# A hybrid decoder layer with routed experts: the second block's rows gathered before they are normed, and normed in place

## The diff under test

The second block's gather reads `p_rows` instead of `x1_rows` and no longer waits for the five stores; that wait moves into the loop, before the third block's gather. The table product carries four more columns, the norm values of the second block's slots. From them VectorE makes the second block's scale `RS1` and shift columns `S51`. TensorE transposes `S51` in the fifth tile of the first block and makes four shift products in the sixth. VectorE norms `XG` in place after the last quarter of `R`, before it splits the first tile of expert weights.

```diff
-        TB = sb("TB", [TT, 2 * NT, 4 * NB1 + 4], F32R, O_M + 24576 + 5120)
+        TB = sb("TB", [TT, 2 * NT, 4 * NB1 + 8], F32R, O_M + 24576 + 5120)
...
             pool.wait_ge(b_tx, 4)
-            pool.wait_ge(s_x1w, 16 * (5 + NT))
-            gather(1, b_xg)
+            gather(1, p_rows)
             with pool.Fori(1, MAXB) as j:
                 with pool.If(j < last):
                     pool.wait_ge(b_tx, 4 * j + 4)
                     passed(pool)
-                    gather(j + 1, b_xg)
+                    pool.wait_ge(s_x1w, 16 * (5 + NT))
+                    passed(pool)
+                    gather(j + 1, x1_rows)
...
+            act.wait_ge(s_t5, 4)
+            act.activation(L50[:, :], BANK[0:5, 3, 0:128], ACT.Copy).then_inc(s_l5, 1)
             for i in range(2):
                 bhi(i, 0, 1)
...
-            tt(TB[:, :, 4 * NB1:4 * NB1 + 4].rearrange("p (c i) k -> p c i k", c=2), ONE[:, :, 0:1].rearrange("p (c i) k -> p c i k", c=2).to_broadcast([TT, 2, NT, 4]),
-               RS4[:, :, :].bitcast(F32).unsqueeze(1).to_broadcast([TT, 2, NT, 4]), ALU.mult)
+            for m in range(2):
+                tt(TB[:, :, 4 * NB1 + 4 * m:4 * NB1 + 4 * m + 4].rearrange("p (c i) k -> p c i k", c=2),
+                   ONE[:, :, m:m + 1].rearrange("p (c i) k -> p c i k", c=2).to_broadcast([TT, 2, NT, 4]),
+                   RS4[:, :, :].bitcast(F32).unsqueeze(1).to_broadcast([TT, 2, NT, 4]), ALU.mult)
...
+            def normed(g, rs, bank, made):
                 x = XG[:, :].rearrange("p (a k) -> p k a", k=KC)[:, 4 * g:4 * g + 4, :]
-                dve.wait_ge(s_q, 2 + g + 1)
-                dve.scalar_tensor_tensor(x, x, RS0[:, 0:1], BANK[:, Q0_BANK[g], :].rearrange("p (k a) -> p k a", k=4), ALU.mult, ALU.add).then_inc(s_x1, 1)
+                dve.wait_ge(s_q, made)
+                dve.scalar_tensor_tensor(x, x, rs[:, 0:1], BANK[:, bank, :].rearrange("p (k a) -> p k a", k=4), ALU.mult, ALU.add).then_inc(s_x1, 1)
...
             dve.sem_inc(r_idx, 1)
+            done(dve.tensor_copy(RS1[:, :], own1[:, 0:1]))
+            done(tt(RS1[:, :], RS1[:, :], own1[:, 1:2], ALU.add))
+            dve.tensor_copy(S51[:, 0:2], own1[:, 2:4])
+            dve.tensor_copy(S51[:, 3:5], S5[:, 3:5].bitcast(F32))
+            dve.tensor_copy(S51[:, 2:3], own1[:, 2:3]).then_inc(s_c5, 1)
             dve.wait_ge(s_x1w, 16 * 5)
...
             for q in range(EARLY_X1, 4 * NT):
                 x1_quarter(q)
+            dve.wait_ge(b_xg, 16)
+            for g in range(4):
+                normed(g, RS1, q_bank(4 * NT + g), 4 * NT + 4 + g + 1)
             for i in range(2):
                 blo(i, 0, 1)
...
+                elif isinstance(j, int) and j == 1:
+                    pe.wait_ge(s_x1, 4 * NT + 4 + g + 1)
...
+                        if i == 4 and c == 0:
+                            pe.wait_ge(b_xh, 4)
+                            pe.wait_ge(s_c5, 3)
+                            pe.transpose(BANK[0:5, 3, 0:128], S51[:, :].bitcast(F32), IDENT[:, :]).then_inc(s_t5, 1)
+                        if i == 5:
+                            pe.wait_ge(s_l5, 4)
+                            pe.wait_ge(s_x1, 4 * NT + c + 1)
+                            own_shift(c, q_bank(4 * NT + c))
```

More of the change, by code:

```diff
@@ L414, in build @@
         L50 = sb("L50", [5, 128], F32R, rt[0] + 2208)
+        S51 = sb("S51", [128, 5], F32R, rt[0] + 3008)
+        RS1 = sb("RS1", [128, 1], F32, rt[0] + 3040)
         S5 = sb("S5", [128, 5], F32R, rt[0] + 2720)
@@ L709, in _, with gather @@
             last_quarter = pool.to_reg(4 * T - 1)
-            def gather(j, landed):
+            def gather(j, rows):
                 pool.tensor_copy(TIXC[:, :], TIX[:, bass.ds(j, 1)]).then_inc(b_ix, 1)
@@ L715, in gather @@
                 passed(pool)
-                gather_rows(x1_rows, landed)
+                gather_rows(rows, b_xg)
             def gather_rows(rows, landed):
@@ L1508, in first_tokens @@
             def first_tokens(g):
+                normed(g, RS0, Q0_BANK[g], 2 + g + 1)
+            def normed(g, rs, bank, made):
                 x = XG[:, :].rearrange("p (a k) -> p k a", k=KC)[:, 4 * g:4 * g + 4, :]
-                dve.wait_ge(s_q, 2 + g + 1)
-                dve.scalar_tensor_tensor(x, x, RS0[:, 0:1], BANK[:, Q0_BANK[g], :].rearrange("p (k a) -> p k a", k=4), ALU.mult, ALU.add).then_inc(s_x1, 1)
+                dve.wait_ge(s_q, made)
+                dve.scalar_tensor_tensor(x, x, rs[:, 0:1], BANK[:, bank, :].rearrange("p (k a) -> p k a", k=4), ALU.mult, ALU.add).then_inc(s_x1, 1)
             dve.wait_ge(r_tabm, 1)
             tab = BANK[:, 2, 0:4 * NB1].rearrange("p (k j) -> p k j", k=4)
-            own = BANK[:, 2, 4 * NB1:4 * NB1 + 4]
+            own, own1 = (BANK[:, 2, 4 * NB1 + 4 * m:4 * NB1 + 4 * m + 4] for m in range(2))
             ts(TIXC[:, :], tab[:, 0, 0:1], ROW_SKIP, LIM[:, 0:1], ALU.add, ALU.min).then_inc(r_tix, 1)
@@ L1948, in shift_turned, with own_shift @@
                 return pe.transpose(BANK[0:5, 7, col:col + TT], C5[:, i, :].bitcast(F32), IDENT[0:TT, 0:TT])
+            def own_shift(g, bank):
+                own = GB5[:, :].rearrange("r (a k) -> r k a", k=KC)[:, 4 * g:4 * g + 4, :]
+                pe.matmul(BANK[:, bank, :], L50[:, :], own, start=True, stop=True).then_inc(s_q, 1)
             def shift_quarter(q):
@@ L1982, in _ @@
                 for i in range(NT):
-                    ins = pe.matmul(BANK[:, 2, 0:4 * NB1 + 4], OH[:, c, i, :], TB[:, NT * c + i, :],
+                    ins = pe.matmul(BANK[:, 2, 0:4 * NB1 + 8], OH[:, c, i, :], TB[:, NT * c + i, :],
                                     start=(c == 0 and i == 0), stop=(c == 1 and i == NT - 1))
@@ L1989, in _ @@
             for g in range(4):
-                own = GB5[:, :].rearrange("r (a k) -> r k a", k=KC)[:, 4 * g:4 * g + 4, :]
-                pe.matmul(BANK[:, Q0_BANK[g], :], L50[:, :], own, start=True, stop=True).then_inc(s_q, 1)
+                own_shift(g, Q0_BANK[g])
             for q in range(2, EARLY_X1):
```

## What the kernel has to compute

```python
x = layer_norm(ALPHA * x + mix, ln1_g[l], ln1_b[l])
ffn = hier_moe(x, ...)
x = layer_norm(ALPHA * x + ffn, ln2_g[l], ln2_b[l])

def hier_moe(x, w_group, b_group, w_router, b_router, w_gate, w_up, w_down):
    xf = x.reshape(-1, D_MODEL)
    ...   # one group of four by g_logits, two of its four experts by e_logits, gates by softmax
    h = jax.nn.silu(jnp.einsum('td,edf->tef', xf, w_gate)) * jnp.einsum('td,edf->tef', xf, w_up)
    y = jnp.einsum('tef,te,efd->td', h, gate.astype(h.dtype), w_down)
```

## Where the time went without the edit

| | us |
|---|---|
| median of 3 runs | 1530.6 |
| lowest, highest | 1524.56, 1534.94 |
| the profiled execution | 1520.81 |
| its span | 1519.0 |

### One profiled run, no edit

How to read it: one execution, slowest core, us unless ns; L and a number is a source line. 1 busy time by engine, 2 the same in 40 slices (tenths; PEclk the granted TensorE clock), 3 DMA queues, 4 the chain that set the end, 5 groups by cost and what they waited for, 6 DMA issues and landing times.

```text
span 1519.0 us, 24101 instructions
## 1 busy us (share of the span) xinstructions
PE 1463.9 (96%) x9374; PEld 1290.0 (85%) x9374; DVE 975.9 (64%) x1219; ACT 748.7 (49%) x869; POOL 190.6 (13%) x99
## 2 busy tenths in 40 slices
PE   8999999999999999999997799999999999999995
PEld 7998898889999999999997358888888888888782
DVE  4234524445777687621223738888888888888786
ACT  4234323334434433411110037778778888777774
POOL 0000000000000000224341001221112212222130
PEclk9999999999999999999999689999999999999998
DMA  8221231122223122534424599999999999999997
GB/s 278 102 86 56 84 112 60 56 84 99 89 81 110 58 93 94 166 133 154 140 84 183 159 379 373 383 392 384 390 380 382 385 384 392 387 385 400 357 289 229
DMA packets 89749, 335.36 MB, mean 221 GB/s; under 512 B 12086, under 2 KB 18790, under 8 KB 60874
## 3 DMA queue, kind: packets, MB, share of 16 engines
q1 hardware_dynamic: 84202, 315.54, 55.8%
q0 software_dynamic: 5472, 18.74, 4.9%
HBM read 313.56 MB, written 40.73 MB: 233 GB/s over the span
## 4 chain that ended last, share of the span: by engine, by line
PE 87%; DVE 6%; DMA 4%; issue 1%; ACT 1%; POOL 0%; DVEq 0%; SPq 0%; POOLq 0%; ACTq 0%
PE BANK L1672 14%; PE BANK L1673 13%; PE BANK L1674 13%; PE BANK L2027 7%; PE BANK L2029 7%; PE BANK L2028 7%; PE BANK L2066 4%; PE BANK L2064 4%; PE BANK L2065 4%; PE BANK L2011 2%; PE BANK L1734 2%; DMA RAWB<-in_w_up 2%; PE BANK L1757 2%; PE BANK L1813 1%; PE BANK L1690 1%
## 5 line engine op out<-in xcount | busy, mean ns | idle before, releaser
L1672 PE MATMUL BANK<-XH,HI 128*128 128x260 f32 x1746 | 504.5, 289 | 1.8 <-DVE RT L1367 1.0
L1542 DVE TENSOR_TENSOR LOB<-RAWB,HIB 128x2048 fp32r<-128x2048 f32 x196 | 448.9, 2292 | 86.4 <-ACT HIB L980 85.4
L1673 PE MATMUL BANK<-XL,HI 128*128 128x260 f32 x1746 | 494.0, 283 | 0.0
L1674 PE MATMUL BANK<-XH,LO 128*128 128x260 f32 x1746 | 493.5, 283 | 0.0
L980 ACT ACTIVATE HIB<-RAWB 128x2048 fp32r<-128x2048 f32 x196 | 376.4, 1920 | 118.9 <-PE BANK L2029 70.5
L1672 PEld LDWEIGHTS BANK<-XH,HI 128*128 128x128 f32 x1746 | 329.8, 189 | 18.2 <-issue 17.5
L1674 PEld LDWEIGHTS BANK<-XH,LO 128*128 128x128 f32 x1746 | 329.8, 189 | 0.0
L1673 PEld LDWEIGHTS BANK<-XL,HI 128*128 128x128 f32 x1746 | 329.7, 189 | 0.0
L2027 PE MATMUL BANK<-HIB,XGH 128*128 128x512 f32 x512 | 203.0, 396 | 4.7 <-issue 3.0
L2029 PE MATMUL BANK<-LOB,XGH 128*128 128x512 f32 x512 | 201.0, 393 | 0.0
L2028 PE MATMUL BANK<-HIB,XGL 128*128 128x512 f32 x512 | 200.8, 392 | 0.0
(11 more groups left out here) (349 smaller groups left out, 1577.9 us busy)
## 6 DMA issues: line engine op xcount, KB each, us to landing
RAWB<-in_w_down SPq DMA_DIRECT2D x68, 1024.0 KB, 11.1
RAWB<-in_w_gate SPq DMA_DIRECT2D x67, 1024.0 KB, 10.4
RAWB<-in_w_up SPq DMA_DIRECT2D x67, 1024.0 KB, 10.8
RAW<-in_w_in SPq DMA_DIRECT2D x39, 1024.0 KB, 5.0
RAW<-in_w_out SPq DMA_DIRECT2D x16, 1024.0 KB, 5.5
Y<-in_xT SPq DMA_DIRECT2D x8, 520.0 KB, 9.1
RT<-in_xT SPq DMA_DIRECT2D x16, 260.0 KB, 5.2
x_rows<-R SPq DMA_DIRECT2D x5, 832.0 KB
```

The costliest lines, as they stand in the source:

```text
L1542: dve.tensor_tensor(LOB[:, s, :], RAWB[:, r, :], HIB[:, s, :].bitcast(F32), ALU.subtract).then_inc(b_lo[s], 1)
L1672: pe.matmul(bank, hw[:, c, :], h, start=(c == 0), stop=False)
L1673: pe.matmul(bank, hw[:, c, :], l, start=False, stop=False)
L1674: ins = pe.matmul(bank, lw[:, c, :], h, start=False, stop=(c == KC - 1))
```

## Expected

TensorE was taken as the limit behind the first-to-second-block junction. Terms 2.3 + 0.4 + 0.9 - 2.0 gave 1.6 us slower, the clock 1.5 to 2 us back: 1530 us, 8 in 10 between 1523 and 1536.

## On the chip

Change in run time: -0.36%.

The changed kernel took 1521.2 us (median of 20 runs, 1518.7 to 1536.7). The kernel before took 1524.1 us (20 runs, 1521.2 to 1534.9). The ratio is 0.9964, with an interval of 0.9946 to 0.9981. Beside the later experiments the same pair gave 0.9972 (0.9950 to 0.9995).

A forecast was written before the change was run, and what follows sets the result against it.

The forecast's parts named there:

- The start of the sum: The time of the kernel before, 1530.6 us, to which the forecast added its net change.
- The net change of -0.6 us: All terms together, added work against removed idle time and clock gain; the prediction called it nearly nothing, forecasting 1530 us.
- The small operations, 0.9 us on the path: Ahead of the first tokens VectorE gets six small operations of about 0.15 us each, delaying the path by 0.9 us.
- The silu copy of the first block: Second block's token transposes now meet this copy on ScalarE, costing about 0.4 us.
- The shift products and the transpose, 2.3 us: Added TensorE work in the first block: four shift products, 2.07 us as a group, and a transpose of about 0.3 us.
- The clock at the junction, an even chance of 1.5 to 2 us: Between first and second block, filling the idle stretch may remove TensorE's clock dip: even chance, 1.5 to 2 us back.
- The fear of late reloads: Strongest way to a slower time: the dip stays and later weight reloads leave TensorE waiting in the second block, 1536 us.

## Looking back

### Why the prediction was wrong

**The cause of the measured gain.** It is, for the larger part, something that the prediction had no term for: the clock of TensorE in the first block. The clock is at half since routing left the engine mostly idle (busy for 14.7 of 31 us), and it has to come back about when the first block's rows are transposed. In 47 of 89 runs of the kernel before it did not, to judge by their times; they took 7.7 us longer (median 1530.4 against 1522.7). One further long run was profiled: its clock stayed at 0.50 until 891 instead of 860, while TensorE was busy without a break, and the first block's products took 48.6 us instead of 34.4. That the others lost their time in the same way is inferred from their mean clock, 0.970 to 0.975 against 0.977 to 0.983. The changed kernel has such a run 2 times in 32. The early gather is not needed for this. With only the wider table and the five small VectorE operations added, which hold the first rows back by about 0.6 us, and with the gather left late, the kernel took 0.9969 of the time before and had 1 long run in 12, where 10 of 17 runs of the kernel before beside it were long. With only TensorE's gap of 0.69 us before the first product filled by four idle transposes, it took 0.9979 and had none in 12, against 10 of 17 again. Idle products behind the first block left 6 of 12 runs long. Of the 5 us between the means of all runs, 1.5 us come from the short runs and the other 3.5 us from the long runs having become rare.

**The start of the sum.** The prediction counted from 1530.6 us, the median of three runs from 1524.6 to 1534.9, and treated the 10 us between them as noise. This is the step that put the measured 1521.2 us outside the range of 1523 to 1536. The profiled execution, 1520.8 us, stood 10 us under that median, and lay beside three runs of which two were long: the sum went by a profile of one kind of run and was added to the time of the other. From the 1524.1 us of 20 runs the same sum would have given 1523.5. The net change of -0.6 us has the right sign. The two traces show -1.3 us at the end of the second block's gate and up products, counted from routing, and the short runs 0.8 to 2.1 us.

**The small operations, 0.9 us on the path.** They measured 0.6 us. The norming of the first rows starts 1.03 us later (855.03 instead of 854.00), but 0.45 us of that stood between the two profiles already in routing. (The silu copy of the first block, counted with 0.4 us, measured about 0.3: TensorE waited 1.26 us between the two groups of transposes, and 0.96 us in the profiles with the gather late and the clock up.) That small operations move the transposes against the moment at which the clock can rise was not seen, and, as far as is known, this is what made them worth more than they cost.

**The shift products and the transpose, 2.3 us.** They took 3.3 us: the first block's products run for 37.7 us instead of 34.4. Each of the four shift products stands alone between two products and costs 0.80 us (1.66 us from one pair of product halves to the next, instead of 0.86), while the group of four in a row took 2.07 us in all. The term was sized by the group. That this error did not matter has another reason: with the shift products and the norming left out, the short runs took 1521.4 us against 1521.2, because TensorE then waited 2.1 us for weights in the second block. The prediction took TensorE for the limit behind this point; without that work the landing of the weights becomes one.

**The clock at the junction, an even chance of 1.5 to 2 us.** The junction is the passage from the first block's last product to the second block's first. The clock stayed at 1.00 from 894 to 908, where it had fallen to 0.50 at 897, and the second block's gate and up products took 21.8 instead of 24.3 us. That is 2.5 us, more than the term. With a pause of 1.92 us put back at that place the clock fell again and the short runs took 5.2 us longer. So this mechanism was right, and it outweighs the work that was added: the second block starts 1.2 us later, counted from routing, and gets 2.5 us back. It can't be had by itself, though: with the wait for the late gather filled by idle products the clock stayed up, TensorE waited 2.6 us for weights, lost the clock there, and the kernel ran at 1.003 of the time before.

**The fear of late reloads.** Three reloads were issued later (the last at 897.30 instead of 891.43), but TensorE had no wait for them in the profile of the changed kernel. The waits for weights appeared where TensorE came to the second block with its clock up and with less work ahead of it than in the changed kernel (2.1 to 2.9 us), and in the long run (1.2 us).

**Why the same kernel runs at two speeds.** In the eight profiles of short runs the clock came back between 0.3 us before and 0.4 us after the end of the transposes, so its moment is not tied to the kernel's own steps. "TensorE: Matmul & The Clock Gate" of the Trainium skill, section "What's actually happening", says that the monitor behind the clock runs free of the kernel, so that the same kernel gets its clock back at another point from run to run. These traces agree. The page ties the return of the clock to sustained work; here a run stayed at 0.50 from 861 to 891 with TensorE busy for 30.00 of 30 us, and the measurement decides.

**What stays open.** Why a delay of 0.6 us ahead of the transposes helps is not shown; that it works through the place of the transposes before the rise is inferred. In the long run with a profile the transposes ended at about 860.2 and the first product came at 860.88, and in the short run of the kernel before at 859.3 and 859.97; one profile of a long run is not enough to show where the border lies. Why the clock, once missed, stays down for so long under full load was not settled. Nor was it tried whether the early gather, with the gap filled as well, gives up its last two long runs.

### What to carry to other kernels

List every timed run with its clock before taking a median: two groups mean that something switches, and a change may act on the switch and not on the path. A short gap of TensorE right where its clock should come back can cost about ten times its length (here 0.69 us and 7.7 us in about half of the runs), and a few idle transposes close it. Before two profiles are subtracted, compare a place that the change can't touch: here 0.45 us of the distance stood there already. Where an engine gains at a junction, ask what it runs into next: in two of the kernels here the gain at the clock was given back to weights that landed late.

### What the runs showed of the hardware that was not expected

- A granted clock of 0.50 lasted through 30 us of unbroken matmuls (861 to 891, busy 30.00 of 30.00 us) and cost 14.2 us in that stage; the group of runs to which it belongs is 7.7 us longer. The length of the matmuls bears the clock out: two product halves took 2.07 us, and 1.13 us in a profiled short run of the same kernel, whose clock was at 1.00 from 860.
- A pause of 1.92 us with a few transposes behind it took the clock to 0.50 for about 10 us and cost 5.2 us. The wait of 1.97 us of the kernel before, and one of 2.14 us with the small operations alone, did the same. In the run with the first gap filled, TensorE stood idle for 1.62 us at the same place and kept its clock at 1.00; whether the length of the gap decides is not shown by these four profiles:

```profile
896.00:898.00 2.00, 0.46 (x2) 0.00 (x0) 0.75 (x1) 0.60 (x1) 0.00 (x0) 1.00 0.97 406
898.00:900.00 2.00, 1.17 (x8) 0.98 (x8) 0.54 (x1) 1.08 (x2) 0.00 (x0) 1.00 1.05 442
```

- A shift product of 5x512 between two f32 products costs 0.80 us of TensorE's time at full clock, although the four in a row at half clock took 2.07 us in all.
